# Loading seven gate and up weight units of the last tile one phase early, into unused parts of other buffers

**Trace summary.** How to read it: one execution, slowest core, us unless ns; L and a number is a source line. 1 busy time by engine, 2 the same in 40 slices (tenths; PEclk the granted TensorE clock), 3 DMA queues, 4 the chain that set the end, 5 groups by cost and what they waited for, 6 DMA issues and landing times.

```text
span 3388.3 us, 58383 instructions; the slowest of 8 cores (3372.1 to 3388.3 us)
## 1 busy us (share of the span) xinstructions
PE 3112.7 (92%) x18298; PEld 1535.0 (45%) x18298; DVE 1614.7 (48%) x2422; ACT 1465.3 (43%) x2671; POOL 819.2 (24%) x1410
## 2 busy tenths in 40 slices
PE   4279989999999999999999999999999999999984
PEld 1134435445454544445454544445444544445443
DVE  3136345554545455453655555454555555454422
ACT  3226336263434526363443626354443626354341
POOL 4133112131212213122221213122221213122121
PEclk8689999999999999999999999999999999999995
DMA  9999953654636364544636364553636364553957
GB/s 140 127 167 183 156 183 116 190 164 114 187 114 204 99 201 127 181 156 125 191 106 211 106 200 128 174 164 114 192 110 211 114 192 132 158 177 108 269 163 219
DMA packets 191047, 539.80 MB, mean 159 GB/s; under 512 B 22680, under 2 KB 61152, under 8 KB 190752
## 3 DMA queue, kind: packets, MB, share of 16 engines
q1 hardware_dynamic: 124928, 436.84, 44.6%
q0 software_dynamic: 64512, 98.40, 12.9%
q10 hardware_dynamic: 1312, 0.81, 0.1%
HBM read 519.67 MB, written 68.24 MB: 174 GB/s over the span
## 4 chain that ended last, share of the span: by engine, by line
PE 74%; DMA 11%; another core or an unknown queue 4%; issue 4%; DVE 3%; POOL 2%; ACT 1%; SPq 0%; DVEq 0%; ACTq 0%; POOLq 0%
PE psF L608 26%; PE psF L624 17%; PE psM L642 12%; PE psM L761 6%; PE psM L654 4%; DMA X<-x_prompt 4%; PE psM L692 3%; DMA y_prompt<-X 2%; DMA fw<-wsc 2%; PE psO L720 2%; PE psM L591 2%; DMA wsc<-w_in 1%; PE psM L696 1%; PE psM L663 1%
## 5 line engine op out<-in xcount | busy, mean ns | idle before, releaser
L608 PE MATMUL psF<-ffnT,fw 128*128 128x512 bf16 (+1 forms) x5984 | 1324.6, 372 | 29.4 <-DMA fw<-wsc 20.5
L608 PEld LDWEIGHTS psF<-ffnT,fw 128*128 128x128 bf16 x5984 | 564.5, 100 | 658.1 <-issue 45.2
L624 PE MATMUL psF<-fw,hT 128*128 128x512 bf16 (+1 forms) x2860 | 662.9, 383 | 15.9 <-DMA fw<-wsc 14.7
L642 PE MATMUL psM<-actT,mw 128*128 128x512 bf16 (+1 forms) x2176 | 501.3, 375 | 29.2 <-DMA mw<-wsc 26.7
L624 PEld LDWEIGHTS psF<-fw,hT 128*128 128x128 bf16 (+1 forms) x2860 | 277.3, 99 | 329.2 <-issue 31.9
L804 ACT ACTIVATE scr<-psF 128x512 f32<-128x512 f32 (+1 forms) x374 | 213.7, 571 | 435.6 <-PE psF L608 433.7
L1010 DVE SCALAR_TENSOR_TENSOR hT<-scr,psF 128x512 bf16<-128x512 f32 (+1 forms) x374 | 246.9, 660 | 243.4 <-PE psF L608 209.1
L1006 DVE SCALAR_TENSOR_TENSOR scr<-scr,psF 128x512 f32<-128x512 f32 (+1 forms) x374 | 244.9, 655 | 214.4 <-ACT scr L804 213.6
L642 PEld LDWEIGHTS psM<-actT,mw 128*128 128x128 bf16 x2176 | 208.4, 99 | 285.6 <-issue 49.2
L923 ACT ACTIVATE pT<-psM 128x512 bf16<-128x512 f32 x464 | 252.4, 595 | 151.1 <-PE psM L696 127.6
L1202 POOL TENSOR_SCALAR st<-st 128x1 f32<-128x1 f32 (+1 forms) x195 | 54.0, 277 | 818.1 <-ACT xsb L956 340.8
(11 more groups left out here) (146 smaller groups left out, 3305.4 us busy)
## 6 DMA issues: line engine op xcount, KB each, us to landing
fw<-wsc SPq DMA_DIRECT2D x544, 512.0 KB, 5.3
mw<-wsc SPq DMA_DIRECT2D x248, 512.0 KB, 5.0
y_prompt<-X POOLq DMA_DIRECT2D x64, 512.0 KB, 7.2
X<-x_prompt POOLq DMA_DIRECT2D x56, 512.0 KB, 9.1
fw<-wsc SPq DMA_DIRECT2D x34, 256.0 KB, 6.0
wsc<-w_in POOLq DMA_DIRECT2D x12, 512.0 KB, 62.7
wsc<-w_gate POOLq DMA_DIRECT2D x11, 512.0 KB, 67.1
wsc<-w_up POOLq DMA_DIRECT2D x11, 512.0 KB, 62.5
```

The costliest lines, as they stand in the source:

```text
L608: i = pe.matmul(psF[t][:, TS], lhsT=wv[:, f % 2, k, :], rhs=ffnT[:, k, TS], start=(k == 0), stop=(k == 7))
L624: i = pe.matmul(psF[t][0:nr, :], lhsT=hT[:, kf, b * 128:b * 128 + nr], rhs=wv[:, kf % 4, :], start=(kf == 0), stop=(kf == NF - 1))
L642: i = pe.matmul(psM[t][:, TS], lhsT=wv[:, m % 2, k, :], rhs=actT[:, k, TS], start=(k == 0), stop=(k == 7))
```

**Timings so far.**

| what | value |
|---|---|
| time, median of 3 runs | 3392.47 us (3383.1 to 3459.65) |
| time of the profiled execution | 3389.89 us |
| span of its slowest core | 3388.3 us (cores: 3372.1 to 3388.3) |
| PE busy | 3112.7 us, 92% |
| DVE, ACT, POOL busy | 48%, 43%, 24% |
| all DMA traffic | 539.80 MB, mean 159 GB/s |
| last phase but one, from its first feed-forward chunk | 3145.6 us of the span |
| last phase, from its first feed-forward chunk | 3312.0 us of the span |

**Task.**

```python
def layer(x, conv_buf, h0, attend, ...):
    xn = rms_norm(x, norm_mix)
    proj = xn @ w_in                                   # 1024 -> 2560
    u, g, q, k, v = split(proj)                        # 512 columns each
    uc, conv_new = causal_conv(u, conv_buf, conv_w, conv_b)
    h, h_last = rg_lru(uc, h0, ...)
    y_lru = gelu(g) * h
    y_att = attend(q, k, v)                            # band of 9 chunks of 64, bias by distance
    mix = concat([rms_norm(y_lru, norm_lru_out), rms_norm(y_att, norm_attn_out)]) @ w_out
    x = x + mix
    xn = rms_norm(x, norm_ffn)
    x = x + (silu(xn @ w_gate) * (xn @ w_up)) @ w_down  # 1024 -> 2816 -> 1024
    return x, conv_new, h_last, k, v

y_prompt = rms_norm(layer(x_prompt, ...)[0], norm_final)
y_sample = rms_norm(layer(x_sample, ...)[0], norm_final)
```

**Change tried.**

- In the phase of the last (sample) tile's feed-forward, the first seven weight units, (g,0), (u,0), (g,1), (u,1), (g,2), (u,2), (g,3), no longer go through the ring `fw`. Each is loaded whole (512 KB) into columns that the sample tile leaves unused: three into `tmp`, one each into `qT`, `actT`, `gbuf` and `upre`. In each of these a partition's 4,096 bytes land in eight pieces of 512 bytes, or, in `gbuf` and `upre`, in four of 1,024.
- SyncE issues the seven in one go at slot 12 of the last phase but one, behind the other loads of that slot. The first waits for the end of the mixer of the phase before, the seventh for the store of v.
- GpSimd's program has the loads of x from the third tile on one slot sooner (slot 4 + b instead of 5 + b).

```diff
+    pre = [(g, i) for i in range(4) for g in "gu"][:7]
...
-                    if ck[1] % 2 == 0:
+                    if ck[1] % 2 == 0 and not (j == J - 1 and (ck[0], ck[1] // 2) in pre):
                         f_loads.append([(j, ck[0], ck[1] // 2), (ck[0], j, ck[1] + 1), now + 2])
...
+    order += [(slot0 + 12, 4, n, ("pre", n)) for n in range(len(pre))]
     order = [o[3] for o in sorted(order, key=lambda o: o[:3])]
...
+        tmpb = tmp[:].bitcast(BF16).rearrange("p q a c -> p (q a) c")
+        gbufb, upreb = gbuf[:].bitcast(BF16), upre[:, :, 128:384].bitcast(BF16)
+
+        def spare(n, k):
+
+            if n < 3:
+                return tmpb[:, k, 128 + 256 * n:384 + 256 * n]
+            if n < 5:
+                return (qT, actT)[n - 3][:, k, 64:320]
+            c = (k % 2) * 256
+            return gbufb[:, k // 2, 128 + c:384 + c] if n == 5 else upreb[:, k // 2, c:c + 256]
+
+        def spare_rows(n):
+            if n < 3:
+                return tmpb[:, :, 128 + 256 * n:384 + 256 * n]
+            if n < 5:
+                return (qT, actT)[n - 3][:, :, 64:320]
+            return gbufb[:, :, 128:640] if n == 5 else upreb
...
-                    if f % 2 == 0:
-                        f_loaded(j, ck[0], f // 2)
-                    wv = fw[:, fslot[j, ck[0], f // 2] % NFW, :].rearrange("p (k a c) -> p a k c", k=8, a=2)
+                    if j == J - 1 and (ck[0], f // 2) in pre:
+                        n = pre.index((ck[0], f // 2))
+                        if f % 2 == 0:
+                            pe.wait_ge(s_pre[n], 16)
+                        wk = lambda k: spare(n, k)[:, (f % 2) * 128:(f % 2 + 1) * 128]
+                    else:
+                        if f % 2 == 0:
+                            f_loaded(j, ck[0], f // 2)
+                        wv = fw[:, fslot[j, ck[0], f // 2] % NFW, :].rearrange("p (k a c) -> p a k c", k=8, a=2)
+                        wk = lambda k: wv[:, f % 2, k, :]
...
-                    if 2 <= p < J and 5 <= s < 5 + tiles[p]["nb"]:
-                        load_x(p, tiles[p], s - 5)
+                    if 2 <= p < J and 4 <= s < 4 + tiles[p]["nb"]:
+                        load_x(p, tiles[p], s - 4)
...
+                elif what == "pre":
+                    n = x[0]
+                    if n == 0:
+                        wait_filled(sp, ("o", J - 2, tiles[J - 2]["nb"] - 1, 1))
+                        sp.wait_ge(g_yl, 4 * (J - 1))
+                    if n == 6:
+                        sp.wait_ge(s_v, 16 * KV[J - 1])
+                    dst = spare_rows(n)
+                    sp.dma_start(out=dst, in_=scratch(pre[n]).rearrange("p (k c) -> p k c", k=dst.shape[1])).then_inc(s_pre[n], 16)
```

More of the change, by code:

```diff
@@ L493, in build @@
         s_y = [sem("y%d" % b) for b in range(4)]
+        s_pre = [sem("pre%d" % n) for n in range(len(pre))]
         s_k, s_v, s_state, s_tail = sem("k"), sem("v"), sem("state"), sem("tail")
@@ L602, in feed_forward @@
                             wait_taken(pe, ("t2", j, b))
-                    if f % 2 == 0:
-                        f_loaded(j, ck[0], f // 2)
-                    wv = fw[:, fslot[j, ck[0], f // 2] % NFW, :].rearrange("p (k a c) -> p a k c", k=8, a=2)
+                    if j == J - 1 and (ck[0], f // 2) in pre:
[8 more added lines that the diff above has]
+                        wk = lambda k: wv[:, f % 2, k, :]
                     t = f_free((ck[0], j, f))
                     for k in range(8):
-                        i = pe.matmul(psF[t][:, TS], lhsT=wv[:, f % 2, k, :], rhs=ffnT[:, k, TS], start=(k == 0),
+                        i = pe.matmul(psF[t][:, TS], lhsT=wk(k), rhs=ffnT[:, k, TS], start=(k == 0),
                                       stop=(k == 7))
```

**After the run.** The kernel now needs 2.0% more time.

The changed kernel took 3524.11 us (median of 4 runs, 3446.33 to 3664.28), the kernel before on the same chip 3387.99 us (median of 4). A ratio leaves out executions in which all four cores of a die ran at a lower clock (here 3584.39 and 3664.28 us, cores 4 to 7 at 0.88 to 0.92 of full clock) and those over 1.5% above the fastest of their kernel, and counts of pairs leave out pairs above 3475 us. Over the rest, 3446.33 and 3463.83 us for the change, the ratio is 1.0204, 95% interval [1.0141, 1.0267]. The profiled execution of the change took 3446.33 us.

The account below looks back on a forecast made before the run. The prediction took the last phase as bound by weight loads and the one before as bound by PE with its DMA also full. From 3392.5 us, minus 10 plus 8 gave about 3390 us, range 3376 to 3406.

Parts of the forecast that it names:

- 10 us gained in the last phase: Last phase, bound by weight loads: seven units, 3.67 MB or 11.8 us at some 310 GB/s, leave it; gain put at 10 us.
- 8 lost in the one before: Last phase but one, PE-bound with DMA full: 3.67 MB more make queued weights late and TensorE stands still; 8 us lost.
- x loads of no effect: GpSimd's earlier x loads: nothing lies between last store and first load, so its instruction sequence stays the same; no effect.
- The sum: Whole kernel: 3392.5 - 10 + 8, about 3390 us; chances 0.01 faster, 0.98 within 2%, 0.01 slower.
- a long stall of the sample mixer: Interleaved sample mixer, each cache and weight load late in turn: even 30 us gives 3412 us, well inside 2%.
- the bytes, 3.67 MB at 313 GB/s: Last phase but one, stretch without spare bandwidth: the seven loads cost at least 11.7 us of it.
- slack in the rings: Weight rings in the last phase but one: they cover a few us of the late loads.
- the mixer's weights: Last phase but one: k and v weights, used at 3191.25 us with no gap to spare, come late behind the burst.

**Why the prediction was wrong.**

The prediction said: about 10 us gained in the last phase, 8 lost in the one before, x loads of no effect, so 3390 us within 3376 to 3406. Measured were a median of 3524.11 us over four executions and, from the two of them that the ratio compares (3446.33 and 3463.83 us), a ratio of 1.0204 [1.0141, 1.0267].

**The step that failed.** The sum took 3392.5 us as a fixed base, and the only way past 2% that it priced was a long stall of the sample mixer, 30 us. It had no term for two cores that leave the other six. In the profiled execution cores 2 and 3 stood 48 and 65 us above the median of the other six, and core 3 made the time, while the change itself, by its two phases, cost 7.4 us.

**The main cause.** Most of the 2% comes from a pair of neighbouring cores and not from the two phases that the change touches: when both cores reach their phase boundaries within some 7 us of each other, each with 2 MB of y stores and 2 MB of x loads, a load of x lands after 12.7 us instead of 9.0, the next tile's transposes wait for it, and both cores lose 5 us a phase, in some ten phases, until they are about 10 us apart. In the first profile of the change cores 2 and 3 were in it and ended at 3428 and 3445 us, the other six at 3366 to 3401. Over five profiles of kernels with full bytes, 4 of 20 pairs began 2.4 to 6.7 us apart and all 4 were slow; 16 began 7.6 us or more apart and none had the steady 5 us. Over 29 executions of the kernel before, 25 of 99 pairs lie over 30 us above the fastest; a second sample of the very same program as the change had 13 of 44 and measured a ratio of 1.007 [1.0023, 1.0117]. These counts go by spans alone: late x loads were seen in the four profiled slow pairs, none of which is of the kernel before. With the y stores and x loads cut to an eighth no pair lost 5 us a phase, not even one whose cores ran 1.5 us apart, and the kernel before took 0.9795 of its time [0.9704, 0.9886], with 0 of 18 pairs over 30 us above the fastest against 9 of 28 with the full bytes. The time of a run is that of its slowest core, so one such pair in four is enough. The Trainium skill, "HBM Reference", section Specifications (TRN2), says that the two cores of a pair share an HBM stack's bandwidth and that a DMA-bound change should be benchmarked with the pair active; the trace agrees in that it is always both cores of a pair, and no run here shows the stack's own rate.

What stays open: the first comparison rests on two executions of the change, 3446 and 3464 us, with one and two such pairs, and on three of the kernel before, 3383 to 3392 us. A fourth of the kernel before took 3459.65 us, as long as one with such a pair, and is not in the ratio; what its cores did is not on record. With it the means are 3455.1 and 3404.7 us and the ratio is 1.015. With one pair in four the rest can be the draw alone; that the change makes such pairs a little more frequent (13 of 44 against 25 of 99) is neither shown nor excluded. That the offset at the start decides is a correlation over 20 pairs, read on the assumption that the spans of two cores start together.

**The last phase, predicted 10 us shorter: right.** TensorE waits for weights in it, and seven units fewer made it 9.0 us shorter (78.8 to 69.8, means of eight cores); on core 3 its waits for gate and up units there fell from 17.2 to 11.3 us. Four profiles of kernels with the early loads and full bytes give 68.7 to 70.0.

**The phase before it, predicted 8 us longer: the mechanism was half seen and the size missed by a factor of two.** It became 16.4 us longer (157.4 to 173.8). The prediction priced the bytes, 3.67 MB at 313 GB/s, and took off a few us of slack in the rings. With the seven loads issued one by one in the full stretch the phase was 7.7 us longer, about the term as predicted. It did say that loads queued behind the burst come late, but expected this of the mixer's weights, which cost core 3 a wait of 1.7 us, and gave the time for which the queue is held no price. The seven issues in one block held SyncE's queue for 17.8 us, the next ring load was issued only after them, and TensorE stood still for 11.4 us and then ran 8 matmuls in 3.57 us instead of 1.73, at 1.2 instead of 2.4 GHz (core 3). Once issued, the ring loads landed in 9.1 and 9.4 us where it had been 8.6 and 9.1, so the time was lost ahead of the issue. The other 8.7 us went away with the block. With the block moved to slot 50 the phase took 158.3 us and the loss was gone but for 0.9 us.

**The x loads, predicted to do nothing: right.** With them put back one slot, every engine's program is the same, instruction by instruction, since GpSimd has nothing between the last store of y and the first load of x.

**The sum.** By the phases the change costs 16.4 - 9.0 = 7.4 us; the fastest pair of each execution says 10.1 us (3368.4 against 3358.3). With y stores and x loads cut to an eighth, the change costs 11.8 us by the median of the slowest core and 16.5 by the fastest pair. That is 0.2 to 0.5%, well inside 2%. Added to 3392.5 us, 7.4 to 11.8 us would have stayed inside the predicted range and 16.5 would have ended 3 us above it.

**What to carry to other kernels.**

A block of prefetches in a queue that also feeds the running phase delays the loads behind it by its whole issue time, here 17.8 us for seven loads of 512 KB, of which TensorE stood still for 11.4; put it where the queue and the DMA have room (here 16 us of loss became 1), or, at half the loss (7.7 instead of 16.4 us), one by one between the others. Before a gain or loss of some us is read from the slowest of eight cores, look at the cores one by one and compare the same phase on all of them: the phases here told +16.4 and -9.0 us cleanly in one profile, while the ratio moved from 1.020 to 1.007 for the same program.

**What the runs showed of the hardware.**

- Two cores of a pair that moved 4 MB each at nearly the same moment saw x loads land in 12.7 us instead of 9.0. Both lost about as much, so their distance grew only from 2.7 to 8.6 us in nine phases and the delay came back in each: 197.5 us a phase instead of 192. Without those bytes a pair 1.5 us apart lost none of these 5 us a phase and kept its distance.
- The issue of a load of 512 KB on SyncE took 0.32 to 0.6 us in many places, but 1.6 us each for seven back to back behind a stretch with a DMA share of 0.71, and 2.5 us each (17.8 us for seven) where the share was 0.97; there the first three took 11.0 us and the other four 1.2 to 1.9 each. 1.6 us for 512 KB is about the pace of the data.
- During the bursts, whose rows land in pieces of 512 bytes and 1 KB, the DMA engines moved 261 GB/s at a share of 0.97 and 0.98; stretches of whole rows had 246 to 329. Whether the pieces cost anything was not separated.
- Two cores of a die ran at a granted clock of 0.81 for about 150 us with TensorE busy for 148.8 of them, while the other two cores of the die had 1.00. It cost them 27 us, once; the cause is open.
